# Loading x by tiles of columns and projecting tile by tile in a decoder block

**Profiler page.** How to read it: one execution, slowest core, us unless ns; L and a number is a source line. 1 busy time by engine, 2 the same in 40 slices (tenths; PEclk the granted TensorE clock), 3 DMA queues, 4 the chain that set the end, 5 groups by cost and what they waited for, 6 DMA issues and landing times.

```text
span 2996.6 us, 54792 instructions; the slowest of 8 cores (2978.6 to 2996.6 us)
## 1 busy us (share of the span) xinstructions
PE 2713.3 (91%) x20544; PEld 1922.8 (64%) x20544; DVE 1527.2 (51%) x2720; ACT 730.5 (24%) x1682; POOL 412.5 (14%) x427
## 2 busy tenths in 40 slices
PE   2978897699999999999869889969999999999994
PEld 2645576467866866866744334856687687687674
DVE  0466645265355355355654665444544544544566
ACT  1633303422022022022135332043202201201212
POOL 2300002310010010010153000041001001001005
PEclk9998999899999999999989999989999999999997
DMA  9522270443443543443766223616345344435332
GB/s 173 91 48 43 43 170 15 85 85 63 86 82 56 96 71 64 86 85 58 123 184 119 47 46 62 151 20 122 62 82 86 67 73 85 71 69 94 67 69 113
DMA packets 73235, 248.19 MB, mean 83 GB/s; under 512 B 7314, under 2 KB 23826, under 8 KB 67858
## 3 DMA queue, kind: packets, MB, share of 16 engines
q0 software_dynamic: 51728, 199.95, 39.3%
q1 hardware_dynamic: 21252, 44.74, 4.4%
HBM read 427.81 MB, written 16.78 MB: 148 GB/s over the span
## 4 chain that ended last, share of the span: by engine, by line
PE 79%; DVE 7%; issue 4%; DMA 4%; ACT 4%; POOL 1%; DVEq 0%; POOLq 0%; ACTq 0%
PE ps L384 52%; PE ps L530 16%; PE ps L498 6%; PE ps L520 2%; ACT arena L556 2%; DMA arena<-x 2%; POOL arena L939 1%; DVE arena L769 1%; DVE arena L719 1%; DVE arena L891 1%; DVE ps L717 1%; DVE arena L739 1%; DMA arena<-w_down 1%; DVE arena L817 1%; DMA arena<-w_out 1%
## 5 line engine op out<-in xcount | busy, mean ns | idle before, releaser
L384 PE MATMUL ps<-arena 128*128 128x342 bf16 (+3 forms) x11088 | 1734.4, 318 | 116.2 <-DMA arena<-x 55.3
L384 PEld LDWEIGHTS ps<-arena 128*128 128x128 bf16 x11088 | 1077.2, 98 | 753.9 <-issue 146.2
L530 PE MATMUL ps<-arena 128*128 128x256 bf16 x4928 | 547.2, 275 | 22.4 <-DMA arena<-w_down 14.9
L603 ACT ACTIVATE arena<-ps 128x342 f32<-128x342 f32 x528 | 238.8, 453 | 1248.2 <-PE ps L384 1248.1
L530 PEld LDWEIGHTS ps<-arena 128*128 128x128 bf16 x4928 | 483.3, 98 | 85.9 <-issue 26.1
L866 DVE TENSOR_SCALAR arena<-arena 128x1024 f32<-128x1024 f32 x176 | 132.0, 750 | 568.4 <-ACT arena L603 567.8
L891 DVE TENSOR_TENSOR arena<-arena,ps 128x256 f32<-128x256 f32 x384 | 157.4, 417 | 209.1 <-PE ps L530 194.5
L498 PE MATMUL ps<-arena 128*128 128x256 bf16 (+1 forms) x2176 | 251.6, 280 | 11.1 <-DMA arena<-w_out 9.0
L498 PEld LDWEIGHTS ps<-arena 128*128 128x128 bf16 (+1 forms) x2176 | 214.8, 99 | 45.9 <-issue 14.5
L919 POOL DMA_DIRECT2D arena<-w_up x176 | 116.3, 664 | 909.1 <-PE ps L384 701.2
L872 DVE SCALAR_TENSOR_TENSOR arena<-arena 128x1024 f32<-128x1024 f32 x176 | 226.0, 1284 | 19.2 <-DVE arena L869 0.9
(11 more groups left out here) (73 smaller groups left out, 1266.1 us busy)
## 6 DMA issues: line engine op xcount, KB each, us to landing
arena<-w_up POOLq DMA_DIRECT2D x176, 512.0 KB, 6.8
arena<-w_down POOLq DMA_DIRECT2D x64, 704.0 KB, 6.4
arena<-w_in POOLq DMA_DIRECT2D x68, 512.0 KB, 6.3
arena<-xtm SPq DMA_DIRECT2D x16, 1024.0 KB, 22.3
arena<-w_out POOLq DMA_DIRECT2D x16, 1024.0 KB, 9.7
out<-arena SPq DMA_DIRECT2D x16, 1024.0 KB, 4.0
arena<-ln SPq DMA_DIRECT2D x8, 1024.0 KB, 16.9
arena<-x POOLq DMA_DIRECT2D x8, 577.0 KB, 34.9
```

Source lines behind the costliest of these rows:

```text
L384: ins = pe.matmul(ps[:, b, 0:n], w[:, kc, :], src[:, kc, t0:t0 + n], start=(kc == 0), stop=(kc == KC - 1))
L530: ins = pe.matmul(ps[:, b, 0:NW], hT[cq][:, r * 128:(r + 1) * 128], w[:, cq, :], start=(cq == 0), stop=(cq == CQ - 1))
L603: act.activation(out=ubuf[:, 2 * (ch % 2) + h, t0:t0 + n], in_=ps[:, b, 0:n], func=AF.Copy).then_inc(free[b], 1)
```

**Old kernel.**

- median of 3 runs: 2994.81 us (2994.32 to 3438.87)
- profiled execution: 2998.12 us, span 2996.6 us
- TensorE busy: 2713.3 us (91%)
- VectorE busy: 1527.2 us (51%)
- ScalarE busy: 730.5 us (24%)
- GpSimd busy: 412.5 us (14%)
- chain that ended last: PE 79%, DVE 7%, issue 4%, DMA 4%, ACT 4%
- mean granted TensorE clock, cores: 0.963 to 0.969

**Reference program.**

```python
p            = x @ W_in                      # columns: q | k | v | B | C | h
attn         = sliding_window_gqa(rope(q), rope(k), v, sinks)     # window 128
conv         = B * causal_depthwise_conv3(C * h)
x            = layer_norm(alpha * x + concat(attn, conv) @ W_out, ln1_g, ln1_b)
u            = causal_depthwise_conv3(x @ W_up);  a, g = split(u)
x            = layer_norm(alpha * x + (silu(a) * g) @ W_down, ln2_g, ln2_b)
# x (2, 8192, 2048) f32, 16 query and 2 key-value heads of 64, D_FF 5632
```

**Change tried.** x is loaded in tiles of columns: for unit 0 three tiles (386, 384 and 384 columns), each in four loads of four chunks of rows, for unit 1 two tiles of 512. The key weight goes ahead of tile 0, the value weight and the first query weight ahead of tile 1, the second query weight ahead of tile 2. TensorE, ScalarE, VectorE and GpSimd follow a common order (`first_order`): keys, values and the first one or two query blocks of a tile as it lands, then the other query blocks. TensorE's wait for the small constants and VectorE's work on them come after the queries. On SyncE's queue the tables are first, then the four small constants, and the norm parameters of unit 0 wait until the last key group has been computed. The gates keep the old tiles of columns.

```diff
--- before.py
+++ after.py
@@ -218,7 +218,7 @@
         full = [es.enter_context(nc.semaphore("ps_full%d" % b)) for b in range(8)]
         free = [es.enter_context(nc.semaphore("ps_free%d" % b)) for b in range(8)]
         const_in = [signal("const_in%d" % i, 16) for i in range(9)]
-        x_in = [signal("x_in%d" % i, 16) for i in range(KC // 2)]
+        x_in = [[signal("x_in%d_%d" % (t, i), 16) for i in range(4)] for t in range(3)]
         tab_in = [signal("tab_in%d" % i, 16) for i in range(2)]
         w_in_slot = [signal("w_in_slot%d" % i, 16) for i in range(NHS)]
         xp_in = signal("xp_in", 16)
@@ -248,11 +248,11 @@
         h_done = signal("h_done")
 
 
-        KT = [tiles(126, XW, 385), tiles(256, XW, 512)]
-        QT = [tiles(254, XW, 342), tiles(256, XW, 512)]
+        KT = [[(126, 386), (512, 384), (896, 384)], tiles(256, XW, 512)]
+        QT = [[(254, 258), (512, 384), (896, 384)], tiles(256, XW, 512)]
         CT = [tiles(252, XW, 343), tiles(256, XW, 512)]
-        BT = QT
-        VG = [[(0, 4), (4, 4), (8, 2)], [(2, 4), (6, 4)]]
+        BT = [tiles(254, XW, 342), tiles(256, XW, 512)]
+        VG = [[(0, 4), (4, 3), (7, 3)], [(2, 4), (6, 4)]]
         FT = tiles(0, MW, 342)
         ROWS = [[HALO] + list(range(NB)), list(range(NB))]
 
@@ -262,6 +262,15 @@
         def queries(i):
 
             return (0, 2) if i == 1 else (2 + (i - 2) * 128, 128)
+
+        def first_order(u):
+
+            if u == 0:
+                head = [("k", 0, 0), ("v", 0, 0), ("q", 0, 0), ("k", 0, 1), ("v", 0, 1), ("q", 0, 1), ("q", 1, 0), ("q", 1, 1),
+                        ("k", 0, 2), ("v", 0, 2), ("q", 0, 2), ("q", 1, 2)]
+            else:
+                head = [(name, j, t) for t in range(2) for name, j in (("k", 0), ("v", 0), ("q", 0), ("q", 1))]
+            return head + [("q", j, t) for j in range(2, 8) for t in range(len(QT[u]))]
 
         def conv_order(u):
 
@@ -446,28 +455,28 @@
                 for h in range(2):
                     chunk(begin((u, "up", ch, t, h)), weights((u, "up", ch, h)), x1T, t0, n)
 
-            for i in (4, 5, 6, 7, 8):
-                pe.wait_ge(const_in[i].s, 16)
             for u in range(NU):
-                for k2 in range(KC // 2):
-                    pe.wait_ge(x_in[k2].s, x_in[k2].at(u))
-                w = weights((u, "k"))
-                for t, (t0, n) in enumerate(KT[u]):
-                    chunk(begin((u, "k", t)), w, xT, t0, n)
-                w = weights((u, "v"))
+                for kind, j, t in first_order(u):
+                    if kind == "k":
+                        for i in range(4):
+                            pe.wait_ge(x_in[t][i].s, x_in[t][i].at(u))
+                        chunk(begin((u, "k", t)), weights((u, "k")), xT, KT[u][t][0], KT[u][t][1])
+                    elif kind == "q":
+                        chunk(begin((u, "q", j, t)), weights((u, "q", j)), xT, QT[u][t][0], QT[u][t][1])
+                    else:
+                        w = weights((u, "v"))
+                        if u == 0 and t == 0:
+                            pe.wait_ge(set_up.s, set_up.at("xzero"))
+                        k0, nk = VG[u][t]
+                        b = begin((u, "v", t))
+                        for i in range(nk):
+                            for kc in range(KC):
+                                ins = pe.matmul(ps[:, b, i * 128:(i + 1) * 128], xT[:, kc, (k0 + i) * 128:(k0 + i + 1) * 128],
+                                                w[:, kc, :], start=(kc == 0), stop=(kc == KC - 1))
+                        ins.then_inc(full[b], 1)
                 if u == 0:
-                    pe.wait_ge(set_up.s, set_up.at("xzero"))
-                for g, (k0, nk) in enumerate(VG[u]):
-                    b = begin((u, "v", g))
-                    for j in range(nk):
-                        for kc in range(KC):
-                            ins = pe.matmul(ps[:, b, j * 128:(j + 1) * 128], xT[:, kc, (k0 + j) * 128:(k0 + j + 1) * 128],
-                                            w[:, kc, :], start=(kc == 0), stop=(kc == KC - 1))
-                    ins.then_inc(full[b], 1)
-                for j in range(8):
-                    w = weights((u, "q", j))
-                    for t, (t0, n) in enumerate(QT[u]):
-                        chunk(begin((u, "q", j, t)), w, xT, t0, n)
+                    for i in (4, 5, 6, 7, 8):
+                        pe.wait_ge(const_in[i].s, 16)
                 ns = len(STEPS[u])
                 for kind, a, t in conv_order(u):
                     if kind == "slot":
@@ -607,15 +616,16 @@
 
             act.wait_ge(const_in[3].s, 16)
             for u in range(NU):
-                for t, (t0, n) in enumerate(KT[u]):
-                    swap(u, ("k", t), n)
-                for g, (k0, nk) in enumerate(VG[u]):
-                    b = landed(act, (u, "v", g))
-                    act.activation(out=v[:, k0:k0 + nk, :], in_=ps[:, b, 0:nk * 128].rearrange("p (a b) -> p a b", a=nk),
-                                   func=AF.Copy).then_inc(free[b], 1)
-                for j in range(8):
-                    for t, (t0, n) in enumerate(QT[u]):
-                        swap(u, ("q", j, t), n)
+                for kind, j, t in first_order(u):
+                    if kind == "k":
+                        swap(u, ("k", t), KT[u][t][1])
+                    elif kind == "q":
+                        swap(u, ("q", j, t), QT[u][t][1])
+                    else:
+                        k0, nk = VG[u][t]
+                        b = landed(act, (u, "v", t))
+                        act.activation(out=v[:, k0:k0 + nk, :], in_=ps[:, b, 0:nk * 128].rearrange("p (a b) -> p a b", a=nk),
+                                       func=AF.Copy).then_inc(free[b], 1)
                 if u:
                     for i in range(NB):
                         act.wait_ge(out_sent[i].s, out_sent[i].at(u - 1))
@@ -776,21 +786,22 @@
 
             dve.memset(krot[:, 0:126], 0.0)
             dve.memset(xT[:, :, 0:126], 0.0).then_inc(set_up.s, set_up.up("xzero"))
-            for i in (0, 1, 2, 3, 5):
-                dve.wait_ge(const_in[i].s, 16)
-            dve.tensor_scalar(out=nsink, in0=sinkp, scalar1=-1.0, scalar2=None, op0=ALU.mult).then_inc(set_up.s, set_up.up("nsink"))
-            dve.tensor_scalar(out=negb, in0=flag, scalar1=-1.0, scalar2=1e30, op0=ALU.add, op1=ALU.mult).then_inc(
-                set_up.s, set_up.up("negb"))
-            dve.wait_ge(set_up.s, set_up.at("negb"))
-            dve.tensor_scalar(out=maskF, in0=sel, scalar1=negb, scalar2=None, op0=ALU.mult).then_inc(set_up.s, set_up.up("maskF"))
             for u in range(NU):
                 for i in range(2):
                     dve.wait_ge(tab_in[i].s, tab_in[i].at(u))
-                for t, (t0, n) in enumerate(KT[u]):
-                    rope(u, ("k", t), t0, n)
-                for j in range(8):
-                    for t, (t0, n) in enumerate(QT[u]):
-                        rope(u, ("q", j, t), t0, n)
+                for kind, j, t in first_order(u):
+                    if kind == "k":
+                        rope(u, ("k", t), KT[u][t][0], KT[u][t][1])
+                    elif kind == "q":
+                        rope(u, ("q", j, t), QT[u][t][0], QT[u][t][1])
+                if u == 0:
+                    for i in (0, 1, 2, 3, 5):
+                        dve.wait_ge(const_in[i].s, 16)
+                    dve.tensor_scalar(out=nsink, in0=sinkp, scalar1=-1.0, scalar2=None, op0=ALU.mult).then_inc(set_up.s, set_up.up("nsink"))
+                    dve.tensor_scalar(out=negb, in0=flag, scalar1=-1.0, scalar2=1e30, op0=ALU.add, op1=ALU.mult).then_inc(
+                        set_up.s, set_up.up("negb"))
+                    dve.wait_ge(set_up.s, set_up.at("negb"))
+                    dve.tensor_scalar(out=maskF, in0=sel, scalar1=negb, scalar2=None, op0=ALU.mult).then_inc(set_up.s, set_up.up("maskF"))
                 dve.wait_ge(set_up.s, set_up.at("maskF"))
                 ns = len(STEPS[u])
                 for kind, a, t in conv_order(u):
@@ -905,10 +916,11 @@
             rope_no = [0]
             x_at = [None]
 
-            def load_x(u, k2):
-                src = (x1_d if u else x0_d)[:, 2 * k2:2 * k2 + 2, :]
-                dst = xT[:, 2 * k2:2 * k2 + 2, 256 if u else 126:XW]
-                pool.dma_start(out=dst, in_=src).then_inc(x_in[k2].s, x_in[k2].up(u))
+            def load_x(u, t, i):
+                t0, n = KT[u][t]
+                s0 = t0 - (256 if u else 126)
+                src = (x1_d if u else x0_d)[:, 4 * i:4 * i + 4, s0:s0 + n]
+                pool.dma_start(out=xT[:, 4 * i:4 * i + 4, t0:t0 + n], in_=src).then_inc(x_in[t][i].s, x_in[t][i].up(u))
 
             def load_next():
                 key, src, before = wseq[seq[0]]
@@ -938,20 +950,25 @@
                 pool.wait_ge(scaled.s, scaled.at((key, r)))
```

(25 more changed lines are left out.)

**Effect.** The edit hardly moved the run time (-0.32%).

| | before | changed |
|---|---|---|
| median | 2994.32 us (2992.62 to 3438.87, 9 runs) | 2988.04 us (2984.87 to 3382.81, 9 runs) |
| profiled execution | 2998.12 us, span 2996.6 us | 2984.87 us, span 2983.3 us |
| TensorE busy | 2713.3 us | 2711.6 us |
| mean granted clock, cores | 0.963 to 0.969 | 0.963 to 0.967 |

The ratio is 0.9968, 95% interval [0.9953, 0.9983], about 9.6 us faster (5 to 14). Measured again later on another chip, the same kernel gave 0.9954 [0.9936, 0.9972], about 14 us. The ratios compare only undisturbed runs, which is why they differ from the ratio of the medians. I take the gain as 10 to 14 us of 2994.

What follows compares the result with a forecast made beforehand. Transfers at about 165 GB/s bound the start, with TensorE waiting for x until 55.25 us. Queries ending at 106 against 129.8 gain 24 us, less some 5: 2994.8 - 19 = 2976 us, range 2966 to 2992.

Steps and rivals of the forecast that it cites:

- the 165 GB/s: Start of unit 0: DMA engines full from 10 us at about 165 GB/s; tiles land at 25, 40.5 and 53 us.
- the gross 24 us: Start of unit 0: queries end at 106 us against 129.8, 24 us gained before deductions.
- The net 19 us: Start of unit 0: 24 us less some 5 us for x in more packets and ScalarE's copies.
- The step that failed: Unit 1: key weight wait 9.61 us either way, x keeps its place among down weights; perhaps 2 us lost.

**Why the direction was right and the size too large.**

The forecast was 19 us faster, 2976 us in a range from 2966 to 2992. Measured were 2988.04 us in the median, 9.6 us faster (5 to 14), and 14 us faster when repeated, both inside the range. The direction and the place were right; the size was up to twice too large.

**The main cause.** TensorE stood idle until all of x was there, 55 us. In the changed kernel it starts at 28 us, does the 10 us of tile 0 while tile 1 is still coming, and from tile 1 at 45 us it goes on until the scores with no stop longer than 1.2 us on any core. The first attention scores come at 115.4 instead of 132.7 us in the mean of the cores, 17.3 us sooner. Both parts of the change make that: with the norm parameters moved and nothing else, x is complete 8.0 us sooner and the scores come 7.7 us sooner; with the projections by tiles and the norm parameters left in front, the scores come 11.5 us sooner. On the four cores that could end last, 10.4 us of that lead were left at the end, in line with the 9.6 us measured.

**Where x lands.** The forecast put tile 0 at 25 us, tile 1 at 40.5 and tile 2 at 53, from 165 GB/s. TensorE began with tile 0 at 27.7 us and with tile 1 at 45.2, in the mean of the cores, and with tile 2 at 58.9 to 60.7 on the five cores that waited for it. So the 165 GB/s were too much for this order of loads. One part is the smaller pieces: with x in twelve pieces and nothing else changed, all of x was 2.7 us later. The rest, 4 us or so, is shown only as a rate, and its cause stays open. DMA summary of core 0 in its first 50 us, first of the changed kernel, then with the norm move alone and x in eight pieces:

```profile
DMA packets 6767, 7.56 MB, mean 151 GB/s; under 512 B 698, under 2 KB 5998, under 8 KB 6766
```

```profile
DMA packets 4251, 8.18 MB, mean 164 GB/s; under 512 B 1374, under 2 KB 1502, under 8 KB 4251
```

The engines are full in both from 10 us on, and the changed kernel moves 151 GB/s where the other moves 164. The Trainium skill, page "DMA: Bandwidth & Descriptors", section "Issuing engines are not separate DMA queues", says that transfers started from different engines run on the same 16 DMA engines and interleave. By that rule SyncE's norm parameters delay GpSimd's x; the trace agrees, with x 8.0 us sooner when they were held back.

The forecast read the traffic before as 165 GB/s from 10 us on. From 25 us on it was 143 to 165. From 10 to 20 us, with the norm parameters and tables beside x, core 0 moved 304 to 315 GB/s, and with the norm parameters held back 151 to 168. So their 2 MB took 8.0 us from x and not the 12.7 that 165 GB/s would make of them.

**The restart.** The forecast had no term for it. TensorE stands 6.9 us between tiles 0 and 1 on core 0, and the 16 matmuls behind take 4.71 us where 2.43 is their time at the full clock: 2.3 us, with a granted clock of 0.50 in the first 3 us. On the three cores that found tile 2 there, these 2.3 us and the 4.7 of tile 1's delay make 7.0. On the other five tile 2 itself came some 6 to 8 us later than forecast, and TensorE waited for it in spite of the restart, so without the restart it would only have waited longer. Either way the gross 24 us of the forecast become 17, which is what the first scores show.

The forecast had taken 5 us off its 24, for x in more packets and for ScalarE's copies. This came near the 7 us that were missing, but partly by luck: between tile 1's start and the scores TensorE waited for no copy, and the restart was not in the sum. The net 19 us were right for this place of the kernel, within 2 us.

**The step that failed** is the one after it. For what follows the queries of unit 0 the forecast counted nothing ("I count nothing there, perhaps 2 us lost"), so that the whole lead was to reach the end. The time is that of the slowest core, and on the four cores that could be slowest the lead shrank from 16.9 us at the first scores to 13.6 at unit 1's start, 10.2 at unit 1's scores and 10.4 at the end. In the repeat it went from 16 to 13 us.

The last of these losses, 3.4 us, is settled in the traces. Unit 1's weights are issued only when the last down weights have been used, and arrive one after another; the order by tiles asks for the third some 7 us and for the fourth some 11 us sooner than before. Core 0, one of the later four, waits 2.18 us for the fourth and works 1.7 us longer behind it for the restart. With unit 1 in the old order the stretch took 75.0 us instead of 78.2, and 75.0 as well with the tiles kept and only the second query block moved behind both tiles. In the time it is not settled: these kernels took 0.9952 to 0.9957 of before, the changed one 0.9968 and 0.9954, all with intervals of 0.15 to 0.2% either way. I had looked at the order of the loads of unit 1 and not at the order in which their weights are asked for.

The other loss, 3.3 us between the first scores and unit 1's start, is explained in part. One piece comes from the change itself: VectorE now prepares the small constants, the mask among them, right after the last query, where its first attention step is due. VectorE on core 0 (start us, us), then TensorE, changed and before:

```profile
114.41 0.55 DVE L711 TENSOR_TENSOR arena<-arena 128x384 f32<-128x384 f32 x1
...
115.21 1.04 DVE L804 TENSOR_SCALAR arena<-arena 128x128 f32<-128x128 bf16 x1
116.49 0.68 DVE L727 COPY_PREDICATED ps<-arena,ps 2x512 f32<-2x512 uint16 x1 [0.24 <-DVE arena L804]
```

```profile
120.19 0.24 PE L405 MATMUL ps<-arena 64*128 64x128 bf16 x2 [0.38 <-ACT arena L565]
...
125.98 0.24 PE L405 MATMUL ps<-arena 64*128 64x128 bf16 x2 [0.61 <-ACT arena L565]
```

```profile
137.47 0.23 PE L396 MATMUL ps<-arena 64*128 64x128 bf16 x2
...
142.62 0.24 PE L396 MATMUL ps<-arena 64*128 64x128 bf16 x2
```

The mask (L804) stands in the chain of waits, and TensorE's next two groups of scores each wait for it by way of ScalarE's exponentials, which they did not before. Waits for ScalarE and VectorE in the 20 us from the first scores on are 1.5 us in the mean of the cores in all seven kernels that project by tiles, and 0.4 us in the three that don't. How much of this 1.1 us still stood at unit 1, no run shows: none that projects by tiles left the mask in front.

Another piece is unit 1's x in shorter rows, for which TensorE waits longer on down weights: on the later four 13.1 us against 11.5 before. With whole rows these waits were 11.1 us again, but the lead still shrank by 2.5 us and the time was the same, so undoing this piece alone bought nothing. On the same four cores the waits for up weights grew from 15.7 to 16.9 us, and that for unit 1's first weight from 24.1 to 25.1. A core that comes to them sooner doesn't get them sooner by as much; why, no run here tells. With the norm move alone, which leaves VectorE's mask and unit 1's x where they were, the lead of 8.1 us at the first scores was 9.1 at unit 1 and 9.1 at the end. So not every lead shrinks on this way; whether its size or the rest of the change makes the difference is not shown.

**What to carry to other kernels.**

When an engine waits for a large load, cut the load the way the work consumes it and hold back what isn't needed yet, whichever queue it is on; both helped here, and together less than their sum (17.3 us against 7.7 and 11.5). Reordering work also reorders what it asks for: check for each stage that reuses the new order whether its weights come fast enough, because 2 us of waiting brought a restart at the low clock too (1.7 us here). Work that is put off has to be put where its engine is idle: the mask, made while x was loading, made TensorE wait for nothing, and for 1 us once it came after the last query. A lead gained at the start is not a gain of the kernel until it has passed every later wait for weights on the slowest core; forecast it there.

**What the runs showed of the hardware.**

Splitting 4.7 MB of x (as written) from eight loads with 2048 rows of about 4.6 KB into twelve with 6144 of about 1.5 KB cost 2.7 us of 55 with the DMA engines full. Taken from the software queue's share of time over the extra packets, the same would have been 7 us: a share of busy engine time overstated what a packet costs.

The two cores of a pair settle apart. Before, the cores stand within 2 us in each pair at the first scores (133.5 and 133.3 us on cores 2 and 3), and 10 us apart at unit 1 (1544.9 and 1534.5); over all profiled executions of this study the two stand 4 to 16 us apart by then, and in 36 of 40 pairs the later one is the one that was later at the first scores. The Trainium skill, page "HBM Reference", section "Specifications (TRN2)", says that the two cores of a domain share its bandwidth. No run here shows that this is the cause; it was not tried with one core of a pair idle.
